# Three key tiles instead of two in the opening loop, with x and their weights in one transfer per chunk

### What is the reference?

```python
h = rms_norm(x, attn_norm)                       # 512 x 1024
qa, ka, va, cq, ckv, kr, gates = split_cols(h @ w_in)
ka = rms_norm(ka.reshape(b, s, 4, 2, 128), da_k_norm)   # 8 key tiles of 128 columns
...
ya = diff_attention(qa, ka, va, rel_bias, lam)
yb = causal_attention(qb, kb, vb)
x = x + (g[:, :, 0] * ya_projected + g[:, :, 1] * yb_projected) @ w_out
x = x + peer(rms_norm(x), ...)                   # the experts
```

### What does the change do?

The opening loop multiplies tiles 0, 1 and 2 for each chunk, nine matmuls (three main by main, three rest by main, three main by rest), and for the last chunk tile by tile. x and the weights of these three tiles lie side by side in memory, chunk by chunk, and come in one transfer per chunk of 0.46 MB; the first chunk comes as two (weights, then x), the last two chunks as one. Tile 2 has a PSUM bank of its own. The parts of the weights are converted per chunk (128x384), and the squares of x, which stood behind the loop, are taken in it, three chunks late. Tile 3 stands where tile 2 stood, and the order behind it closes up. The load of a small table (turns) is issued later on ScalarE's queue. Main lines of the diff:

```diff
-X_PIECES = ((0, 1), (1, 2), (2, 4), (4, 6), (6, 8))
-PIECE_OF = (0, 1, 2, 2, 3, 3, 4, 4)
-LAG = 6
+OPENING = 3
+PAIR = T + OPENING * P
+PIECES = ((0, 1), (1, 2), (2, 3), (3, 4), (4, 5), (5, 6), (6, 8))
+PIECE_OF = (0, 1, 2, 3, 4, 5, 6, 6)
+SQUARES_BEHIND = 3
...
+        opening = alias.enter_context(nc.sbuf_tensor("opening", [P, 2 * SLOT], F32))
+
+    def x_chunk(c):
+        return opening[:, c * PAIR:c * PAIR + T]
+
+    def w_chunk(c):
+        return opening[:, c * PAIR + T:(c + 1) * PAIR]
...
+    def key_bank(k):
+
+        return (2, 3, 5)[k] if k < OPENING else 2 + (k - OPENING) % 2
...
-            load_keys(0, HALF, half_in[0])
-            load_x(0)
-            load_x(1)
-            load_x(2)
-            load_keys(HALF, D, half_in[1])
-            load_x(3)
-            load_keys(D, 2 * D, ka_in[0])
-            load_x(4)
+            sp.dma_start(w_chunk(0), dram["first_w"][:, :]).then_inc(first_w_in, 16)
+            sp.dma_start(x_chunk(0), dram["first_x"][:, :]).then_inc(open_in[0], 16)
+            for n, (start, end) in enumerate(PIECES):
+                if n:
+                    sp.dma_start(opening[:, start * PAIR:end * PAIR], dram[f"open{n}"][:, :]).then_inc(open_in[n], 16)
+            sp.dma_start(ring[1][:, OPENING * D:], dram["keys3"][:, :]).then_inc(ka3_in, 16)
...
-            load_keys(2 * D, 4 * D, ka_in[1])
...
+                    return mm(bank[key_bank(k)], open_part[a][:, at:at + P], x_part[b][:, c, :], start=start, stop=stop)
+
+                for c in range(DC - 1):
+                    pe.wait_ge(open_hi, c + 1)
+                    pe.wait_ge(x_hi, c + 1)
+                    for k in range(OPENING):
+                        product(k, c, 0, 0, start=(c == 0))
+                    pe.wait_ge(open_lo, c + 1)
+                    for k in range(OPENING):
+                        product(k, c, 1, 0)
+                    pe.wait_ge(x_lo, c + 1)
+                    for k in range(OPENING):
+                        product(k, c, 0, 1)
+                pe.wait_ge(open_lo, DC)
+                pe.wait_ge(x_lo, DC)
+                for k in range(OPENING):
+                    product(k, DC - 1, 0, 0)
+                    product(k, DC - 1, 1, 0)
+                    product(k, DC - 1, 0, 1, stop=True).then_inc(k_mm, 1)
...
+                if at == 1:
+                    pe.wait_ge(k_out, OPENING)
...
-            key_product(2)
+            key_product(3)
             key_sums(0)
-            key_product(3)
             pe.wait_ge(own_normed, DC)
...
-            half_of_first(0, half_hi)
-            act.wait_ge(first_in, 16)
+            def x_square(c):
+                if c >= 2:
+                    act.wait_ge(x_summed, max(c - 2, 1))
+                nc.scalar.activation(x_squares[c % 2], x_chunk(c), ACT.Square).then_inc(x_squared, 1)
+
             for c in range(DC):
-                act.wait_ge(x_in[PIECE_OF[c]], 16)
-                copy(x_part[0][:, c, :], ring[0][:, c * T:(c + 1) * T], gain(G_ATTN + c)).then_inc(x_hi, 1)
-                if c == DC // 2 - 1:
-                    half_of_first(1, w_hi)
-                if c == LAG - 1:
-                    weights_hi(1)
-            act.dma_start(turns, dram["turns"][:, :]).then_inc(turns_in, 16)
+                act.wait_ge(*((open_in[PIECE_OF[c]], 16) if c else (first_w_in, 16)))
+                copy(open_part[0][:, c * OPENING * P:(c + 1) * OPENING * P], w_chunk(c)).then_inc(open_hi, 1)
+                if c == 0:
+                    act.wait_ge(first_in, 16)
+                    act.wait_ge(open_in[0], 16)
+                copy(x_part[0][:, c, :], x_chunk(c), gain(G_ATTN + c)).then_inc(x_hi, 1)
+                if c >= SQUARES_BEHIND:
+                    x_square(c - SQUARES_BEHIND)
+            weights_hi(3)
             act.dma_start(consts[:, G_COLS:C_FIRST], dram["head"][:, :]).then_inc(consts_in, 16)
             act.dma_start(consts[:, C_FIRST:], dram["consts"][:, :]).then_inc(consts_in, 16)
             act.wait_ge(own_in, 16)
             nc.scalar.activation(q_tmp[:, 0:T], hoT[:].rearrange("p c t -> p (c t)"), ACT.Square
                                  ).then_inc(own_squared, 1)
-            def x_square(c):
-                if c >= 2:
-                    act.wait_ge(x_summed, max(c - 2, 1))
-                nc.scalar.activation(x_squares[c % 2], ring[0][:, c * T:(c + 1) * T], ACT.Square).then_inc(x_squared, 1)
-
-            for c in range(DC // 2):
+            for c in range(DC - SQUARES_BEHIND, DC):
                 x_square(c)
             act.wait_ge(gained, 1)
             key_out(0)
-            weights_hi(2)
-            for c in range(DC // 2, DC):
-                x_square(c)
...
-            half_of_first(0, half_hi, half_lo)
-            for c in range(DC):
-                dve.wait_ge(x_hi, c + 1)
-                v.scalar_tensor_tensor(x_part[1][:, c, :], ring[0][:, c * T:(c + 1) * T], gain(G_ATTN + c),
-                                       x_part[0][:, c, :].bitcast(F32), ALU.mult, ALU.subtract).then_inc(x_lo, 1)
-                if c == DC // 2 - 1:
-                    half_of_first(1, w_hi, w_lo)
-                if c == LAG - 1:
-                    weights_lo(1)
             def x_add(c):
                 dve.wait_ge(x_squared, c + 1)
                 if c >= 2:
                     dve.wait_ge(x_summed, c - 1)
                 v.tensor_tensor(x_sum[:], x_sum[:] if c >= 2 else x_squares[0], x_squares[c % 2], ALU.add).then_inc(x_summed, 1)
 
-            for c in range(1, DC // 2):
-                x_add(c)
-            weights_lo(2)
-            for c in range(DC // 2, DC):
+            for c in range(DC):
+                cols = slice(c * OPENING * P, (c + 1) * OPENING * P)
+                dve.wait_ge(open_hi, c + 1)
+                v.tensor_tensor(open_part[1][:, cols], w_chunk(c), open_part[0][:, cols].bitcast(F32), ALU.subtract
+                                ).then_inc(open_lo, 1)
+                dve.wait_ge(x_hi, c + 1)
+                v.scalar_tensor_tensor(x_part[1][:, c, :], x_chunk(c), gain(G_ATTN + c),
+                                       x_part[0][:, c, :].bitcast(F32), ALU.mult, ALU.subtract).then_inc(x_lo, 1)
+                if c > SQUARES_BEHIND:
+                    x_add(c - SQUARES_BEHIND)
+            weights_lo(3)
+            for c in range(DC - SQUARES_BEHIND, DC):
...
-            weights_lo(3)
...
+    pair = [np.concatenate([xT[:, c]] + [tile[:, c * P:(c + 1) * P] for tile in ka[:OPENING]], axis=1) for c in range(DC)]
+    shared["first_x"], shared["first_w"] = (np.ascontiguousarray(part) for part in (pair[0][:, :T], pair[0][:, T:]))
+    for n, (start, end) in enumerate(PIECES):
+        if n:
+            shared[f"open{n}"] = np.concatenate(pair[start:end], axis=1)
+    shared["keys3"] = np.ascontiguousarray(ka[OPENING])
```

More of the change, by code:

```diff
@@ L118, in program @@
     by_distance = nc.dram_tensor("by_distance", [DA_HEADS, BIAS_LEN], F32).ap()
+    with ExitStack() as alias:
+        opening = alias.enter_context(nc.sbuf_tensor("opening", [P, 2 * SLOT], F32))
[3 more added lines that the diff above has]
+        return opening[:, c * PAIR + T:(c + 1) * PAIR]
     ring = []
@@ L145, in program @@
         prob_hi = alias.enter_context(nc.sbuf_tensor("prob_hi", [P, TB, T], F32R))[:]
+    with ExitStack() as alias:
+        alias.enter_context(nc.sbuf_tensor("first_two_keys", [P, 2 * T], F32))
+        open_rest = alias.enter_context(nc.sbuf_tensor("open_rest", [P, DC * OPENING * P], F32R))
     region_b, region_c = sb("region_b", [P, 4096]), sb("region_c", [P, 9 * T])
@@ L165, in program @@
     tok_part = [tok_hi, tok_lo]
+    with ExitStack() as alias:
+        open_part = [alias.enter_context(nc.sbuf_tensor("open_main", [P, DC * OPENING * P], F32R)), open_rest]
     room_b = sb("room_b", [P, DC * T])
@@ L253, in program @@
     w_in = [sem(f"w_in{r}") for r in range(RING)]
-    x_in, ka_in = [sem(f"x_in{c}") for c in range(len(X_PIECES))], [sem("ka_in1")] + [sem("ka_in23")] * 2
-    half_in, half_hi, half_lo = [sem(f"half_in{k}") for k in range(2)], sem("half_hi"), sem("half_lo")
+    open_in, first_w_in, ka3_in = [sem(f"open_in{n}") for n in range(len(PIECES))], sem("first_w_in"), sem("ka3_in")
+    open_hi, open_lo = sem("open_hi"), sem("open_lo")
     first_in, consts_in, own_in, turns_in, rel_in, row_out, bias_in, keys_in, uv_in, mla0_in, stored = (sem(n) for n in (
@@ L296, in program @@
     dve_inner, act_inner = sem("dve_inner"), sem("act_inner")
-    used = {"x": [(x_lo, DC), (x_squared, DC)], "ka0": [(w_lo, 4)], "qa0": [(qa_mm, 1)], "qa1": [(qa_mm, 2)],
-            "ka1": [(w_lo, 8)], "cq": [(cq_mm, 1)], "ckv": [(w_lo, 11)], "uq0": [(uq_mm, 1)], "uq1": [(uq_mm, 2)],
+    opened = [(x_lo, DC), (x_squared, DC), (open_lo, DC)]
+    used = {"x": opened, "ka0": opened + [(w_lo, 1)], "qa0": [(qa_mm, 1)], "qa1": [(qa_mm, 2)],
+            "ka1": [(w_lo, 5)], "cq": [(cq_mm, 1)], "ckv": [(w_lo, 8)], "uq0": [(uq_mm, 1)], "uq1": [(uq_mm, 2)],
```

(57 more changed lines are left out.)

### What does the profiler show before the change?

One profiled execution on the slowest core, in us unless ns is written; L12 is line 12 of the kernel. 1 busy time (PEld: TensorE's weight loads), 2 busy tenths in 40 slices (PEclk: granted clock), 3 DMA queues, 4 the chain that ended last, 5 costly groups with the idle time before them and its releaser, 6 DMA issues.

```text
span 425.5 us, 4916 instructions; the slowest of 8 cores (422.1 to 425.5 us)
## 1 busy us (share of the span) xinstructions
PE 322.4 (76%) x1804; PEld 190.0 (45%) x1804; DVE 215.7 (51%) x476; ACT 152.6 (36%) x341; POOL 64.3 (15%) x76
## 2 busy tenths in 40 slices
PE   2899999999999999999866571655174756466565
PEld 1666676767546588766434330322041222222222
DVE  2664431425769870121375979835963343343343
ACT  3774541643659642141212450611232112112111
POOL 0000100000000000000061442242053233233000
PEclk9999999999999999999998867585575555655555
DMA  7999969958995997999789999999999999999993
GB/s 194 325 316 326 330 141 244 339 184 252 295 320 173 269 316 204 310 328 280 268 237 322 342 329 342 333 344 336 332 323 342 332 334 336 331 339 317 337 315 125
DMA packets 17596, 125.11 MB, mean 294 GB/s; under 512 B 2047, under 2 KB 2431, under 8 KB 5924
## 3 DMA queue, kind: packets, MB, share of 16 engines
q0 software_dynamic: 9792, 68.16, 48.4%
q1 hardware_dynamic: 7196, 55.39, 42.2%
q10 hardware_dynamic: 584, 1.24, 1.0%
HBM read 124.52 MB, written 0.27 MB: 293 GB/s over the span
## 4 chain that ended last, share of the span: by engine, by line
PE 44%; DMA 32%; DVE 11%; issue 4%; ACT 4%; another core or an unknown queue 2%; SPq 1%; POOL 1%; POOLq 0%; DVEq 0%; ACTq 0%
DMA ring<-in_experts,chosen 23%; PE wide_bank L489 15%; PE wide_bank L509 12%; DMA ring<-in_experts,last_rows 7%; PE wide_bank L896 4%; DMA ring<-in_x 3%; DVE region_c L1558 2%; PE wide_bank L523 2%; PE wide_bank L738 2%; PE wide_bank L515 1%; PE wide_bank L749 1%; PE wide_bank L561 1%; ACT region_a L907 1%; DVE logits L1216 1%
## 5 line engine op out<-in xcount | busy, mean ns | idle before, releaser
L896 PE MATMUL wide_bank<-ring,region_c 128*64 128x256 f32 x384 | 82.1, 588 | 63.7 <-ACT region_c L907 57.4
L1558 DVE CUSTOM_DVE_ANT_0 region_c<-ring,wide_bank 128x1024 f32<-128x1024 f32 x48 | 58.6, 1221 | 55.3 <-DMA ring<-in_experts,chosen 52.3
L896 PEld LDWEIGHTS wide_bank<-ring,region_c 128*64 128x64 f32 x384 | 36.1, 204 | 109.6 <-ACT region_c L907 82.1
L470 POOL DMA_INDIRECT ring<-in_experts,chosen x47 | 44.2, 941 | 244.7 <-DVE chosen L1510 163.2
L1165 ACT ACTIVATE region_b<-region_b,small 128x1 f32<-128x1 f32 x64 | 18.7, 292 | 133.7 <-DVE region_b L1558 133.6
L509 PE MATMUL wide_bank<-x_part,w_part 128*128 128x512 f32 x216 | 51.9, 396 | 0.0
L509 PEld LDWEIGHTS wide_bank<-x_part,w_part 128*128 128x128 f32 x216 | 39.9, 188 | 10.5 <-issue 2.4
L1181 DVE TENSOR_TENSOR w_part<-ring,w_part 128x1024 fp32r<-128x1024 f32 x10 | 12.3, 1226 | 37.4 <-ACT w_part L907 37.4
L896 PE MATMUL wide_bank<-room_b,region_c 128*64 128x256 f32 x88 | 17.3, 535 | 10.9 <-ACT region_c L907 8.6
L523 PE MATMUL wide_bank<-x_part,w_part 128*128 128x512 f32 x48 | 14.7, 458 | 9.7 <-ACT x_part L907 9.7
L489 PE MATMUL wide_bank<-ring,hoT 128*64 128x256 f32 x192 | 21.8, 380 | 0.0
(11 more groups left out here) (281 smaller groups left out, 460.0 us busy)
## 6 DMA issues: line engine op xcount, KB each, us to landing
ring<-in_w SPq DMA_DIRECT2D x13, 2048.0 KB, 17.7
ring<-in_w SPq DMA_DIRECT2D x2, 1536.0 KB, 12.2
ring<-in_w SPq DMA_DIRECT2D x3, 1024.0 KB, 8.1
ring<-in_w SPq DMA_DIRECT2D x2, 1152.0 KB, 10.8
region_a<-in_w SPq DMA_DIRECT2D x2, 1024.0 KB, 8.1
ring<-in_xtok SPq DMA_DIRECT2D x1, 2048.0 KB, 10.4
room_e<-in_w SPq DMA_DIRECT2D x2, 1024.0 KB, 12.5
room_b<-in_w SPq DMA_DIRECT2D x1, 2048.0 KB, 23.6
```

The lines of the kernel that those rows point to most:

```text
L470: nc.gpsimd.indirect_dma_start(pair_rows(i % DEEP), None, dram["experts"][:, :], bass.IndirectOffsetOnAxis(ap=chosen[:, i:i + 1], axis=0)) ...
L896: last = mm(bank[SUM_BANKS[half]][g * OWN:(g + 1) * OWN, 0:256], weighted_eye[:, i % DIAGS, :], expert_rows(1, i % DEEP)[:, at:at + 256], ...
L1558: v.tensor_tensor_reduce(product, expert_rows(0, i % DEEP), h2_rows, 1.0, 0.0, ALU.mult, ALU.add, dots[:, i:i + 1]).then_inc(dotted, 1)
```

### How fast was the old version?

| what | before |
|---|---|
| median of 3 executions | 429.15 us (429.11 to 456.19) |
| the profiled execution | 427.26 us |
| its span on the slowest core (core 4) | 425.5 us |
| TensorE busy | 322.4 us (76%) |
| VectorE busy | 215.7 us (51%) |
| ScalarE busy | 152.6 us (36%) |
| bytes moved, mean rate | 125.11 MB, 294 GB/s |
| chain that ended last | TensorE 44%, DMA 32%, VectorE 11% |

### Faster or slower?

Run time went up by 3.8%.

| | before | changed |
|---|---|---|
| median on the first chip | 437.87 us (429.11 to 456.19, 4 executions) | 445.45 us (442.62 to 449.05, 4 executions) |
| ratio, changed to before | | 1.0378, 95% interval 1.0285 to 1.0471 |
| span of the profiled execution | 425.5 us | 441.0 us |
| TensorE busy | 322.4 us | 345.6 us |
| mean granted clock by core | 0.798 to 0.812 | 0.732 to 0.749 |

The change measured 3.8% slower. In this ratio before's two executions at 446.59 and 456.19 us count as disturbed and are left out of it, while three of the change's, whose lower clock is on all eight cores, count in full; the fourth of the change is left out.

What follows compares the result with a forecast made beforehand. It took TensorE to bound the opening loop, ending as before, with a 5.59 us tile removed behind it; weight conversion limited the gain to about 5.4 us. Most reaching the end gave 429.15 - 5.2 = 424.0 us, range 421.5 to 428.0.

Steps and rivals of the forecast that it cites:

- The sum: Whole kernel: about 5.4 us gained at the fifth tile, most of it reaching the end, 429.15 - 5.2 = 424.0 us.
- 63 matmuls of 0.236 us: Opening loop: TensorE's products from the second chunk, at about 9.7 us, end at 24.6 us, where the old loop ended.
- The way to the other side: Opening loop: larger pieces arrive late, stalls until about 31 us, later loads slip, 430.5 us; no chance of its own.
- the bound of the new loop: Opening loop: TensorE is the limit, nine matmuls (2.1 us) for each 0.46 MB (1.5 us) transferred.
- the fifth tile start at 37.8 us: Behind the loop: fifth tile's product starts 5.6 us earlier than 43.43 us; its weights' conversion ends at 37.85 us.
- The gain at the end: End of kernel: slack in the weight stream from 53 to 100 us lets most of about 5.4 us reach the end.

### Why was the prediction wrong?

The prediction was 424.0 us, a gain of 5.2 us from 429.15, with 0.95 on "within 2%"; measured on that chip were 442.6 to 449.1 us, 3.8% slower.

**The main cause.** The loop of three tiles lets TensorE work without a gap from 9.3 us on, where it used to wait for x, and in the profiled execution its granted clock then fell from 1.00 to 0.81, between 12.5 and 16.7 us on all eight cores, and stayed there until 176.4 to 177.3 us, through most of the part of the kernel that TensorE bounds. (A fall, here and below, is a core whose mean granted clock over the execution is 0.773 or lower; all others are at 0.787 or higher.) A key tile of 24 matmuls rose from 5.6 to 6.4 us. In an execution where only cores 6 and 7 fell, they ended at 439 us and the other six at 415 to 417 us: 22 to 24 us for the fall, about six times the 3.8 us that the change gains without one. The change does not force it but makes it frequent: on three other chips 8 of 17 executions of the change had a fall and 0 of 50 of the kernel before, and on the chip of the result all four of the change. With three gaps put back into TensorE's opening, and nothing else of the change undone, 1 of 12 fell, against 5 of 7 without them on the same chip (a chance of 0.01 if both were equally prone).

**The step that failed.** The sum priced every matmul behind the start at the rate of the kernel before, "63 matmuls of 0.236 us", and took it as given that this rate doesn't depend on how TensorE is loaded. The trace of the kernel before had shown 1.00 up to 225 us on its slowest core, and nothing in its rows there showed 0.81. That price is right for a clock of 1.00; it was carried over to an opening in which TensorE works differently. With it the chances went wrong: slower by over 2% had 0.02. What the runs showed in place of the one rate is a tile of 6.4 us instead of 5.6 and a fallen core that ends 22 to 24 us later.

The Trainium skill, in "TensorE: Matmul & The Clock Gate" (section "Seeing it yourself"), tells of such a level: a peak-current limiter takes the clock to 13/16, 1.95 GHz, "once three cores of a die run dense matmuls", and it says to budget for 1.95 GHz for sustained dense matmuls on all cores. By that level, this trace agrees: 0.81 is 13/16. By the condition it doesn't: the kernel before has TensorE busy without a gap on all eight cores from 24 to 100 us, and its trace shows 1.00 there, on every core.

As a rival with a chance of its own, the lower level would have given about the time that was measured: the forecast of 424.0 us and the 22 to 24 us of a fallen core make 446 to 448 us, where 442.6 to 449.1 us were measured. That sum is partly luck, since it starts from a kernel before of 429.15 us, and on three other chips that kernel took 423.1 to 423.4 us.

**The way to the other side** that the prediction named, larger pieces arriving late, didn't come: the second chunk landed at 7.99 us (8.05 before), and without a fall the loop ended at 24.53 us. The 31 us that it gave for the end of a stalled loop had no working.

**What was right, where the clock held.** The prediction had TensorE and not the transfers as the bound of the new loop: 63 matmuls in 15.12 us from 9.41 us, end 24.53 us (forecast 24.6). It had the fifth tile start at 37.8 us: measured 37.75 us, against 43.43 us before, with its weights ready at 37.34 us, so that the load was nearly the bound too, as forecast. (From its own figures the gain there is 43.43 - 37.85 = 5.6 us; it wrote 5.4.) The gain at the end was mis-sized, 5.2 us forecast and 3.8 us measured (419.3 against 423.1 us on one chip; 0.9915, 0.9899 to 0.9932). In the chains the lead is 5.4 us at one of the products ahead of the experts (205.74 against 211.13 us), and 4.3 us where the wait for the first expert rows begins (234.11 against 238.38 us); between them lies a wait of 7.57 us for another core or an unknown queue that was 7.08 us before. Those two traces are of different chips, and what took the last microsecond wasn't isolated.

**What stays open.** Why a gapless opening has this effect and the gapless stretch of the kernel before from 17 us on doesn't. Filling the early gaps of the kernel before with 18 extra matmuls gave 3 falls of 22, against 0 of 33 of that kernel as it is, and against 3 of 10 of the change on the same two chips; that is too few to say whether something else of the change adds to the effect. One pause of TensorE in the change's opening left 2 falls of 7, and the squares of x moved behind the loop left 1 of 4, so neither is enough to rule a fall out. These falls differ in size from the change's (the fallen cores ended at 427 to 456 us, the change's on three chips at 438 to 440 us), and when the clock fell in them isn't known. Part seems to be the chip: the same kernel fell in 0 of 4, 3 of 6, 5 of 7 and 4 of 4 executions on four chips.

### What carries over to other kernels?

A gap filled on TensorE is priced at the clock that it will have, not at the clock of the old trace: for a kernel on all cores, keep the lower level as a rival with its own time, here 22 to 24 us, about six times the gain. Read the granted clock and the span of every core before anything else; two cores at 0.75 beside six at 0.80 to 0.82 in one execution price the level without another run. And when a fall is a matter of chance, a median of four can be the clock's and not the kernel's: count the executions with a fall, on more than one chip, and compare those without one apart from them.

### What did the runs show of the hardware?

- A granted clock of 0.81 between the two levels of 1.2 and 2.4 GHz (0.50 and 1.00 in the rows), entered between 12.5 and 16.7 us, while TensorE worked without a gap, and left by all eight cores between 176.4 and 177.3 us, though TensorE is 48.1 of 50 us busy from 180 to 230 us.
- It comes by pairs: in the 19 executions with a fall whose cores are on record, cores 0 and 1, 2 and 3, 4 and 5, or 6 and 7 fell together, one pair, two or three, or all four; never one core of a pair alone. The sentence on the limiter in the Trainium skill, "TensorE: Matmul & The Clock Gate" (section "Seeing it yourself"), speaks of the whole die; here the measurement differs: in six executions of the changed kernel one pair fell alone, and the other two cores of its die kept a mean of 0.80 to 0.82.
- On one of the eight cores the clock stood at 0.50, its lower level, from 158 to 165 us, while TensorE was busy without a gap; the seven others were at 0.81 there.
- In the stretch from 120 to 175 us of the trace with the fall, the chain lies on TensorE alone, where without it VectorE has 22 us of the chain and ScalarE 5: at the lower clock TensorE bounds a stage that it shared before.
